# An encoder block with experts: the casts of expert weights in halves of sixteen rows

### Which function is being tuned?

```python
def block(x):                         # x: (8, 4096, 1024) f32
    h = rmsnorm(x)
    q, k, v, cb, cc, cx, g_attn, g_conv = split(h @ w_in)      # 4352 columns
    q, k = partial_rope(rmsnorm(q)), partial_rope(rmsnorm(k))
    attn = windowed_gqa(q, k, v, sink)           # |i-j| <= 128, 8 heads, 2 kv heads
    conv = cb * conv3(cc * cx)
    merged = sigmoid(g_attn) * (attn @ w_a) + sigmoid(g_conv) * (conv @ w_c)
    x = x + merged @ w_out
    h2 = rmsnorm(x)
    # top-1 group of 4, then top-2 of its 8 experts, for each token
    for each token t, for each chosen expert e of 32:
        y = (silu(h2[t] @ w_gate[e]) * (h2[t] @ w_up[e])) @ w_down[e]
        x[t] += gate[t, e] * y
    return x
```

### What does the change do?

Each cast covers 16 rows in place of 32. A stage of GpSimd's program has eighteen places for them in place of nine, so the same rows are cast in the same stages. They stand between the small operations, as the diff shows. The wait ahead of the second part counts twice as many DMAs.

```diff
-                e.wait_ge(sem["pc%d" % r], 16 * (4 * NE // 2))
+                e.wait_ge(sem["pc%d" % r], 16 * (8 * NE // 2))
...
             def expert_cast(s, place):
-                part = 9 * s + place
-                if not 0 <= part < 4 * NE:
-                    return
-                rows = slice(part * 32, (part + 1) * 32)
+                part = 18 * s + place
+                if not 0 <= part < 8 * NE:
+                    return
+                rows = slice(part * 16, (part + 1) * 16)
                 e.dma_start(out=web_d[rows, :].rearrange("r (c n) -> r c n", c=6), in_=we_l[:, rows, :].rearrange("c r n -> r c n")).then_inc(sem["pc%d" % (part % 2)], 16)
...
                 expert_cast(it, 0)
                 x_rstd(it + 2, 0)
+                expert_cast(it, 1)
                 k_rope(n)
-                expert_cast(it, 1)
+                expert_cast(it, 2)
                 k_rstd(n)
+                expert_cast(it, 3)
                 x2_rstd(p, 0)
-                expert_cast(it, 2)
                 x2_rstd(p, 1)
+                expert_cast(it, 4)
                 scatter(it - 2)
-                expert_cast(it, 3)
+                expert_cast(it, 5)
                 halo(n)
-                expert_cast(it, 4)
+                expert_cast(it, 6)
                 q_rstd(n, 0)
+                expert_cast(it, 7)
                 q_rstd(n, 1)
+                expert_cast(it, 8)
                 q_rope(n, 0)
-                expert_cast(it, 5)
+                expert_cast(it, 9)
                 q_rope(n, 1)
+                expert_cast(it, 10)
                 merge(it, 0)
+                expert_cast(it, 11)
                 merge(it, 1)
-                expert_cast(it, 6)
+                expert_cast(it, 12)
                 x_rstd(it + 2, 1)
+                expert_cast(it, 13)
                 merge(it, 2)
                 merge(it, 3)
-                expert_cast(it, 7)
+                expert_cast(it, 14)
                 merge(it, 4)
+                expert_cast(it, 15)
                 merge(it, 5)
-                expert_cast(it, 8)
+                expert_cast(it, 16)
                 merge(it, 6)
+                expert_cast(it, 17)
                 merge(it, 7)
```

### Where does the old version spend its time?

One profiled execution on the slowest core, in us unless ns is written; L12 is line 12 of the kernel. 1 busy time (PEld: TensorE's weight loads), 2 busy tenths in 40 slices (PEclk: granted clock), 3 DMA queues, 4 the chain that ended last, 5 costly groups with the idle time before them and its releaser, 6 DMA issues.

```text
span 1688.9 us, 30990 instructions; the slowest of 8 cores (1640.9 to 1688.9 us)
## 1 busy us (share of the span) xinstructions
PE 1223.4 (72%) x9858; PEld 841.9 (50%) x9858; DVE 832.1 (49%) x1913; ACT 665.5 (39%) x1294; POOL 777.2 (46%) x1133
## 2 busy tenths in 40 slices
PE   1669967989998998898889987088878788740000
PEld 1457755766776676576667665044434444420000
DVE  2236544656565665555546555136434444433346
ACT  1336434545454554544535532044434444430000
POOL 4434544645664464464455342545444444434232
PEclk9779989999999999998999999589999989975555
DMA  9999989799999999979989524899896989769999
GB/s 197 175 151 126 155 75 114 139 103 107 147 140 107 114 155 105 96 134 103 108 123 113 108 63 144 181 333 330 297 319 225 334 283 318 259 212 333 314 303 351
DMA packets 111147, 316.50 MB, mean 187 GB/s; under 512 B 23531, under 2 KB 26988, under 8 KB 106496
## 3 DMA queue, kind: packets, MB, share of 16 engines
q0 software_dynamic: 67904, 169.04, 62.7%
q1 hardware_dynamic: 38480, 128.70, 25.8%
q10 hardware_dynamic: 4608, 16.78, 2.4%
HBM read 389.99 MB, written 143.16 MB: 316 GB/s over the span
## 4 chain that ended last, share of the span: by engine, by line
PE 44%; DMA 26%; issue 8%; POOL 6%; DVE 6%; another core or an unknown queue 6%; ACT 2%; SPq 0%; DVEq 0%; ACTq 0%; POOLq 0%
PE ps L423 9%; DMA arena<-x 9%; DMA arena<-y_scr,arena 8%; PE ps L592 7%; DMA arena<-web_scr,arena 6%; PE ps L331 5%; PE ps L611 4%; PE ps L450 3%; PE ps L412 3%; PE ps L342 2%; DMA arena<-w_in 2%; PE ps L435 2%; PE ps L439 2%; PE ps L371 2%
## 5 line engine op out<-in xcount | busy, mean ns | idle before, releaser
L423 PE MATMUL ps<-arena 128*128 128x256 bf16 x2048 | 259.4, 281 | 9.7 <-issue 9.5
L592 PE MATMUL ps<-arena 128*128 128x512 bf16 x768 | 208.7, 401 | 28.1 <-DMA arena<-web_scr,arena 25.4
L423 PEld LDWEIGHTS ps<-arena 128*128 128x128 bf16 x2048 | 204.9, 101 | 43.6 <-issue 10.7
L1446 POOL DMA_INDIRECT arena<-web_scr,arena x96 | 96.0, 1000 | 184.6 <-PE ps L611 160.6
L743 ACT ACTIVATE arena<-ps 128x512 bf16<-128x512 f32 x128 | 76.3, 599 | 211.7 <-PE ps L423 200.1
L972 DVE SCALAR_TENSOR_TENSOR arena<-arena,ps 128x512 f32<-128x512 bf16 x128 | 86.5, 685 | 128.7 <-PE ps L439 109.0
L1327 POOL TENSOR_TENSOR arena<-arena 128x256 bf16<-128x256 f32 x128 | 105.5, 833 | 96.0 <-DVE arena L972 92.8
L331 PE MATMUL ps<-arena 128*128 128x256 bf16 x1024 | 133.5, 286 | 14.3 <-DMA arena<-w_in 14.3
L709 ACT ACTIVATE arena<-ps,arena 128x512 bf16<-128x512 f32 x188 | 125.2, 682 | 37.7 <-PE ps L371 28.3
L1233 DVE SCALAR_TENSOR_TENSOR arena<-arena,ps 128x256 f32<-128x256 bf16 x96 | 40.6, 423 | 185.4 <-ACT arena L848 137.5
L592 PEld LDWEIGHTS ps<-arena 128*128 128x128 bf16 x768 | 73.4, 102 | 108.5 <-issue 50.4
(11 more groups left out here) (205 smaller groups left out, 2541.9 us busy)
## 6 DMA issues: line engine op xcount, KB each, us to landing
web_scr<-we_l POOLq DMA_DIRECT2D x128, 384.0 KB
y_scr<-arena SPq DMA_DIRECT2D x96, 512.0 KB
arena<-x SPq DMA_DIRECT2D x64, 512.0 KB, 9.3
out<-arena SPq DMA_DIRECT2D x32, 512.0 KB
arena<-out SPq DMA_DIRECT2D x32, 512.0 KB
out<-arena ACTq DMA_DIRECT2D x32, 512.0 KB
h_scr<-arena SPq DMA_DIRECT2D x32, 256.0 KB
arena<-w_in POOLq DMA_DIRECT2D x3, 2048.0 KB, 63.5
```

What stands on the lines that cost most here:

```text
L423: ins = e.matmul(pg[:, half * 256:(half + 1) * 256], lhsT=Win[:, k, base + m * 128:base + (m + 1) * 128], rhs=hT[s % 2][:, k, :], start=(k ...
L592: ins = e.matmul(psb[1 + t % 2][:, :], lhsT=XT[t % 3][:, k, :], rhs=Wge[w][:, k, :], start=(k == 0), stop=(k == 7))
L1446: e.indirect_dma_start(out=Wall[w], out_offset=None, in_=web_d[:, :], in_offset=bass.IndirectOffsetOnAxis(ap=widx[:, b:b + 1], axis=0), bo ...
```

### What were the times without the change?

| what | value |
|---|---|
| time, median of 3 (range) | 1702.94 us (1690.04 to 1711.21) |
| profiled execution: time | 1690.54 us |
| profiled execution: span of its slowest core | 1688.9 us |
| spans of the eight cores | 1640.9 to 1688.9 us |
| TensorE matmul busy | 1223.4 us (72%) |
| VectorE busy | 832.1 us (49%) |
| ScalarE busy | 665.5 us (39%) |
| GpSimd busy | 777.2 us (46%) |
| issues of casts on GpSimd | 128, from 62.7 to 940.0 us |
| software DMA queue | 169.04 MB, 62.7% of the 16 engines' span |
| hardware DMA queue of SyncE and others | 128.70 MB, 25.8% |

### What was expected?

The prediction took the first part to be bound mostly by TensorE, with the DMA engines fully busy too. From 1703 us, +8 us for added issues and -3 us for less DMA interference gave 1708 us, range 1684 to 1736.

### Faster or slower?

The kernel now needs 1.3% more time.

The changed kernel takes 1719.22 us (median of 42 executions, 1705.4 to 1802.4); the kernel before, in executions on the same chips, 1710.55 us (median of 42, 1682.88 to 1802.92). The ratio is 1.0126, with a 95% interval of 1.0101 to 1.0151: slower by 1.3%, some 21 us. Executions in which the cores of a die ran at a lower clock, or which took over 1.5% more than their kernel's fastest, are left out of every ratio and mean here, and the traces of five experiments, which are of such executions, are not used for stage times. So the ratio need not equal the ratio of the medians.

A forecast was written before the change was run, and what follows sets the result against it.

The forecast's parts named there:

- Where it is bound: First part, about 60 to 950 us: bound mostly by TensorE, with the DMA engines reading as fully busy too.
- The added issues, +8 us: GpSimd, first part: 128 more issues of 603 ns, 77 us in all, a tenth of it exposed: +8 us.
- The saving on interference, -3 us: VectorE's 59.8 us of waits for residual-row loads: halved casts make bursts a little flatter, saving 3 us.

### Why was the prediction right in its number and wrong in one of its terms?

The prediction was 1708 us, range 1684 to 1736, most likely within 2%. The time measured is 1719.22 us, inside the range and within 2%. But it counted on +5 us, from a base of 1703 us, and by the ratio the kernel lost 21 us; the medians are only 9 us apart. That the number fits is owed to the width of the range, which would have held no change at all as well. Of its two terms one was about right and one had the wrong sign.

- **Where it is bound.** TensorE bounds the first part, with the DMA engines busy beside it: right that TensorE's waits decide. Its busy time did not change (1223.4 and 1222.2 us), and a mean stage went from 60.2 to 61.5 us.
- **The added issues, +8 us.** The prediction took 128 issues of 603 ns, 77 us, and let a tenth through, a share that no row gave. The issues of half the rows take 552 ns, so 64 us were added. That little of GpSimd's time reaches the end agrees with the runs: with 146.5 us of idle arithmetic added to GpSimd in the kernel before, and no DMA more, the ratio was 1.0007 (0.9909 to 1.0106). If the cost grows in proportion, the 64 us are worth at most 0.5%, or 8 us.
- **The saving on interference, -3 us.** This is the step that failed, in its sign. VectorE's wait for the residual rows was to shrink; on the slowest core it grew from 59.8 to 132.9 us, and on the mean of the cores from 62 to 112 us. Smaller casts did not make room for the loads of x. What lengthened the wait isn't shown: it was 82 us on the mean of the cores with the one half-cast behind merge 3, and 62 us with the last four behind merge 7.
- **What the prediction did not see.** It asked what each issue costs its own engine, and not what the order of starts does to the neighbour. One of the new half-casts, between the second inverse root of x and merge 2, pushed merges 2 and 3 of GpSimd to the moment where VectorE starts the norm of the odd tile. The merges start first by 0.02 us, and the norm takes 2.46 us in place of 1.27 in nearly every stage. SyncE's load of x waits for that norm, the residual load stands behind it in SyncE's order, and the masks of the attention behind the residual addition: 1.2 us a stage over 14 stages, 17 us at most.

**The cause.** The loss comes with the half-casts themselves: twice as many small DMAs issued in the first part, whose stages took 61.5 us in place of 60.2. It is not the bytes, which are the same, and by the slowest core not mainly GpSimd's time. It follows the number of issues: with 64 casts of 64 rows in place of 128 of 32 the ratio to the kernel before was 0.9946 (0.9898 to 0.9995), with 256 of 16 rows 1.0126 (1.0101 to 1.0151). The collision at the norm is real in the trace but isn't shown to be the main piece. For it speaks that with this one half-cast moved behind merge 3 and nothing else changed, the ratio to the kernel before was 1.0015 (0.9938 to 1.0092) where it had been 1.0126; and that of two kernels that differ in this half-cast alone, the last four being behind merge 7 in both, the one with the collision was at 1.0148 and the one without at 1.0060. Against it speaks more: these two kernels, compared directly on one chip, differ by 5.6 us (error 4) in the slowest core and by 1.8 us (error 4) in the mean of the cores; without the collision a stage took 61.7 us and with it 61.5 us; and a kernel with five half-casts in a row had a ratio of 1.0230 with no collision at all.

**What stays open.** How the 1.26% divides. The mean of the eight cores, which is steadier than the slowest one, rose by 15 us (error 4) with the half-cast moved and by 21 us (error 3) with all five behind merge 7, so by this measure the collision is worth only a part, perhaps a small one. The attempt to put the collision into the kernel before did not bring it about, so it was not shown in that direction. How much is due to the DMAs and how much to GpSimd's time for issuing them is bounded only by the slowest core of the run with arithmetic added, which rests on two executions. And by which wait an issue more costs its 0.14 to 0.17 us was not found: the packets of the casts did not get slower, and VectorE's wait for the loads of x was back at 62 us, its value before, in the kernel with the last four half-casts of a stage moved behind the last merge, while that kernel's ratio was 1.0148. So the loss doesn't need that wait to grow, though it grew in the changed kernel. The Trainium skill, in "DMA: Bandwidth & Descriptors", section "Anatomy of one DMA — SWDGE (gpsimd) path", gives about 2 us of fixed cost for a DMA of this kind; an estimate from that page would be 256 us for 128 of them if nothing overlapped. The loss measured is a twelfth of it.

### What carries over to other kernels?

When small work is put between the operations of one engine, ask what it shifts, and not only how long it takes: a shift of half a microsecond decided here which of two engines ran first, each stage anew. What such a collision costs has to be measured apart: it looked like the cause in the trace, and with it gone a stage was no shorter. Look for operations of the neighbour whose duration, not whose wait, has changed; a list of waits doesn't show it, the smallest, median and largest duration of each line does. And cutting transfers into smaller ones with the same bytes isn't free: when they run in the background, try larger ones too.

### What did the runs show of the hardware?

- An issue of a cast on GpSimd is mostly fixed: 546 ns (median on the slowest core) for 16 rows, 617 ns for 32, 693 ns for 64. Halving 32 rows saves about a tenth of it.
- A VectorE operation on two on-chip inputs (128x1024) and GpSimd's additions (128x256) don't overlap: the later one lasts longer by about what the first has left, 2.49 against 1.27 us behind two additions of 1.41 us together, and 1.70 against 0.73 us. The same VectorE line beside a mere issue of a cast isn't lengthened: in even tiles it stayed at 1.28 us with an issue that had begun 0.15 us before it.
- Issues of another queue were longer where casts are issued in quick succession. SyncE's store of the normed rows took 1.04 us on average after the change against 0.50 before; the ones that ran beside a cast's issue averaged 2.34 us (57 of them), the others 0.55 us (151), and the longest 7.03 us. A long issue also has more time to meet one, so the numbers are no measure of the effect of a single cast.
- A lower share of the DMA engines did not shorten the waits for their loads: from 200 to 950 us the share, averaged over the cores, fell from 0.94 to 0.83 after the change, and VectorE's wait for the loads of x rose from 62 to 112 us.
